# Moving the narrow fold, the last half products, the router fold and the bf16 parts in a decoder layer

## The chip, the cores and the metric

The kernel runs on one core of a Trainium2 chip. The metric is the device time in microseconds, the median of several executions.

## The reference

One decoder layer over 256 tokens of width 1024: two token mixers side by side, then routed experts, then a gated embedding. Cut to what bears on the change:

```python
xn = rms_norm(h, norm_mix[i])
proj = jnp.einsum('bsd,de->bse', xn, w_in[i])          # all projections of both mixers
gdn_qkv, gdn_z, gdn_a, gdn_b, fox_qkv, fox_f, merge = split_cols(proj, IN_SPLITS)
qkv = jax.nn.silu(causal_depthwise_conv(gdn_qkv, conv_w[i]))
log_alpha = -jnp.exp(a_log) * jax.nn.softplus(gdn_a + dt_bias)   # narrow columns: a, b, f
beta = jax.nn.sigmoid(gdn_b)
log_f = jax.nn.log_sigmoid(fox_f + fox_f_bias)         # later summed along the tokens
o_f = forgetting_attention(q_f, k_f, v_f, log_f)       # 16 heads
y_f = o_f @ w_branch_fox
h = h + (gate_a * y_a + gate_f * y_f) @ w_out
hn = rms_norm(h, norm_ffn[i])
scores = jax.nn.sigmoid(hn @ w_router)                 # 64 experts, the best 8 of each token
h = h + routed(hn, top8(scores + router_bias)) + shared_expert(hn)
h = h + sigmoid(rms_norm(h) @ w_ple_gate) * rms_norm(p @ w_ple)
```

## The kernel before

The 256 tokens are two tiles of 128. Twelve channel products (two channel tiles each) come first, then the attention projections, the delta rule, eight pairs of attention heads, the branch and output products, the second norm, the router with the shared expert, and a loop over 32 pairs of experts whose weights stream in through three slots. Each engine has its own program in order, and semaphores tie them: `filled` counts the bank writes of TensorE, `drained` the reads that free a bank. The 1024-wide square products are computed from seven half products (`product(p, k)`) instead of eight, with sums on VectorE beside them. Some half products are put between the steps of the attention heads (`BESIDE_ATTENTION`), to fill TensorE while the softmax is made on the other engines. The normed activations go to the expert loop as three bf16 parts (`hparts`), which together hold the f32 value.

Of the kernel before, what the change touches and what calls it, by code (L numbers as in the profile page):

```python
# [128 lines left out]
def program(nc, x, p, norm_mix, w_in, conv_w, a_log, dt_bias, gdn_norm, fox_f_bias, q_norm, k_norm,  # L129
# [3 lines left out]
    with ctx:  # L133
# [3 lines left out]
        def sem(name):  # L137
            return ctx.enter_context(nc.semaphore(name))
# [185 lines left out]
        hidT_filled, hidT_ready, shared_done = sem("hidT_filled"), sem("hidT_ready"), sem("shared_done")  # L324
        parts_ready, gparts_ready = sem("parts_ready"), sem("gparts_ready")
        passes_ready = sem("passes_ready")
# [105 lines left out]
        def _(sp):  # L432
# [102 lines left out]
            for n in range(NT):  # L535
                for j in range(2):
                    wait_drained(sp, f"e.{n}.{j}")
            sp.wait_ge(parts_ready, 2 * NT)
            load_down(0, slice(0, 2))
# [108 lines left out]
        def _(act):  # L648
# [16 lines left out]
            def drain(name, dst, func=ACT.Copy, cols_used=512, **kw):  # L665
                wait_filled(act, name)
                a.activation(dst, ps(name)[:, 0:cols_used] if len(dst.shape) == 2 else  # L667
                             ps(name)[:, 0:cols_used].rearrange("p (a b) -> p a b", a=dst.shape[1]), func, **kw).then_inc(drained[place[name][0]], 1)
# [165 lines left out]
            def normed_columns(n):  # L834
                for j in range(2):
                    drain(f"hT.{n}.{j}", actT[:, 4 * j:4 * j + 4, n * P:n * P + P])

            normed_columns(0)
            embedding(0, 1)
            embedding(1, 0)  # L840
            normed_columns(1)
            embedding(1, 1)
            drain("routerT", routerT, cols_used=S)
            drain("router", sg[:, :, :], ACT.Sigmoid, cols_used=P)

            for n in range(NT):
                act.wait_ge(xn_ready, NT + n + 1)
                a.activation(hparts[:, 0, n, :], hn[:, n, :], ACT.Copy).then_inc(parts_ready, 1)

# [32 lines left out]
        def _(pe):  # L882
# [34 lines left out]

            def half_product(o, lhs, rhs, fresh):

                for c in range(HC):  # L920
                    ins = t.matmul(o[:, :], lhs[:, c, :], rhs[:, c, :], start=fresh and c == 0, stop=c == HC - 1, skip_group_check=not fresh)  # L921
                return ins
# [74 lines left out]
            def beside(name):  # L997
# [8 lines left out]
                else:  # L1006
                    key_products(name)

            for c2 in range(12):
                if c2 == 0:  # L1010
                    pe.wait_ge(first_loaded, 16)
                    w = wring[0]
                else:
                    w = weights(W_QKV + c2 // 2)
                o = open_bank(f"qkv.{c2}")
                for i in range(2):
                    col = (2 * c2 + i) % 4 * P
                    for c in range(KC):
                        if c2 + i == 0 and c % 4 == 0:
                            for n in range(NT):  # L1020
                                wait_drained(pe, f"xT.{n}.{c // 4}")
                        ins = t.matmul(o[:, i * S:i * S + S], w[:, c, col:col + P], actT[:, c, :], start=(c == 0), stop=(c == KC - 1))  # L1022
                close(ins, f"qkv.{c2}")
                if c2 == 0:
                    pe.wait_ge(rows_loaded, 16 * 7)
                    transposes("cols", [rows[0:R_ALL, :]], R_ALL)
                if c2 == 0:
                    pe.wait_ge(small_loaded, 32)
                    o = open_bank("smallT")
                    for half in range(2):  # L1030
                        for q in range(4):
                            c = 4 * half + q
                            ins = t.matmul(o[32 * q:32 * q + 32, 0:S], wsm[:, c, :], actT[:, c, :], start=(half == 0), stop=(half == 1))
                    close(ins, "smallT")
                if c2 == 1:
                    wait_drained(pe, "smallT")
                    pe.wait_ge(folds_made, 1)
                    o = open_bank("small")
                    for n in range(NT):
                        ins = t.matmul(o[:, 32 * n:32 * n + 32], narrowT[:, n * P:n * P + P], fold32[:, :], start=True, stop=True)  # L1040
                    close(ins, "small")
                if c2 == 2:

                    pe.wait_ge(logs_ready, 2)
                    pe.wait_ge(consts, 6)
                    o = open_bank("cum")
                    for k, m in enumerate((tri, ones)):
                        for n in range(NT):
                            lo = 48 * k + 24 * n
                            ins = t.matmul(o[:, lo:lo + 24], m[:, :], la[:, n, :], start=True, stop=True)  # L1050
                    close(ins, "cum")
                if c2 == 3:
                    pe.wait_ge(gb_split, 1)
                    part_transposes("gbT", [gb3[:, 0]])
                if 4 <= c2 < 8:
                    spread_rows(f"gb.{c2 - 4}")
                if c2 > 3:
                    convolved(TQ_BESIDE[c2])
# [124 lines left out]
            def fillers(g):  # L1183
                for p, k in BESIDE_ATTENTION[g]:
# [4 lines left out]
                    product(p, k)  # L1189

            products(0)
            products(1)
            for g in range(8):
                if g < 6:
                    fillers(g)
# [3 lines left out]
                if g < 6:  # L1199
                    products(g + 2)  # L1200
                else:
                    fillers(g)
                name = f"pv.{g}"
# [9 lines left out]
                close(ins, name)  # L1213
            for g in range(4):
                wait_drained(pe, f"pv.{g}")
            product(YF_, 1)
            for g in range(4, 8):
# [32 lines left out]
            def normed_columns(n):  # L1250
                pe.wait_ge(xn_ready, NT + n + 1)
                for j in range(2):
                    transposes(f"hT.{n}.{j}", [hn[:, n, P * c:P * c + P] for c in range(4 * j, 4 * j + 4)])

# [15 lines left out]
            pe.wait_ge(shared_loaded, 32)  # L1270
            def shared(n, w, lo):
                o = ps(f"sh.{n}")
                for c in range(KC):
                    ins = t.matmul(o[:, lo:lo + DE], actT[:, c, n * P:n * P + P], w[:, c, :], start=(c == 0), stop=(c == KC - 1))  # L1274
                return ins
# [15 lines left out]
            open_bank("sh.0")  # L1291
            shared(0, sgw, 0)
            wait_drained(pe, "routerT")
            pe.wait_ge(folds_made, 2)
            for n in range(NT):
                ins = t.matmul(o[:, NE * n:NE * n + NE], routerT[:, n * P:n * P + P], fold64[:, :], start=True, stop=True)
            close(ins, "router")
            close(shared(0, suw, DE), "sh.0")
            pe.wait_ge(onehot_ready, 1)
# [37 lines left out]

            pe.wait_ge(parts_ready, 2 * NT)
            wait_drained(pe, "rank")
# [88 lines left out]
        def _(dve):  # L1428
# [48 lines left out]
            for c2 in range(12):  # L1477
                nm = f"qkv.{c2}"
                wait_filled(dve, nm)
                for s in range(4):  # L1480
                    for i in range(2):
# [6 lines left out]
                        else:  # L1488
# [4 lines left out]
                            else:  # L1493
                                k = step(ins)
                if c2 == 1:

# [5 lines left out]
                    seq(v.tensor_scalar(t_s, u_s, -1.0, None, ALU.mult))  # L1502
                    v.tensor_tensor(t_s, t_s, u_s, ALU.max).then_inc(logs_ready, 1)
                    dve.wait_ge(soft, 3)
                    seq(v.tensor_scalar(t_s[:, :, 0:8], u_s[:, :, 0:8], 0.0, None, ALU.max))
# [386 lines left out]
            def normed(n):  # L1892
                dve.wait_ge(rinv_made, NT + n + 1)
                v.scalar_tensor_tensor(out=hn[:, n, :].rearrange("p (c q) -> p c q", c=KC), in0=h[:, n, :].rearrange("p (q c) -> p c q", c=KC),
                                       scalar=rinv_x[1][:, n:n + 1], in1=ngain.rearrange("p (q c) -> p c q", c=KC),
                                       op0=ALU.mult, op1=ALU.mult).then_inc(xn_ready, 1)

# [12 lines left out]
            embedding(0, 1)  # L1910
            embedding(1, 0)
            embedding(1, 1)

# [16 lines left out]

            for n in range(NT):
                dve.wait_ge(parts_ready, n + 1)
                for j in range(2):
                    wait_filled(dve, f"hT.{n}.{j}")
                seq(v.tensor_tensor(hn[:, n, :], hn[:, n, :], hparts[:, 0, n, :], ALU.subtract))
            def shared_hidden(n):
# [35 lines left out]
            place_tokens(slice(0, 2))  # L1972
            for n in range(NT):
                seq(v.tensor_copy(hparts[:, 1, n, :], hn[:, n, :]))
                v.tensor_tensor(hparts[:, 2, n, :], hn[:, n, :], hparts[:, 1, n, :], ALU.subtract).then_inc(parts_ready, 1)
            shared_hidden(1)
# [130 lines left out]
```

## Time and profile before

| what | value |
|---|---|
| time, median of 3 (lowest, highest) | 930.91 us (929.65, 931.52) |
| the profiled execution: its time, its span | 931.98 us, 930.0 us |
| TensorE busy (PE) | 910.9 us, 98% of the span |
| VectorE busy (DVE) | 382.8 us, 41% |
| ScalarE busy (ACT) | 195.0 us, 21% |
| chain that ended last, by engine | PE 90%, DMA 4%, DVE 2%, ACT 2%, issue 1% |
| HBM traffic | 286 GB/s over the span, 419 to 423 GB/s in most slices of the expert loop |
| mean granted TensorE clock | 0.995 |

The span is the time from the first to the last instruction of one core. In a row of the timeline the bracket at the end gives the idle time of the engine just before the row, and what ended it. In the windows the granted clock is a share of full speed.

### The profile page before, as it was taken

What the parts mean: (1) busy time and instruction counts of PE and PEld (TensorE: products, weight loads), DVE (VectorE), ACT (ScalarE), POOL (GpSimd) and SP (SyncE); (2) the same over time, 40 slices, a digit from 0 to 9 for tenths busy, and PEclk for the clock granted to TensorE, in tenths of its full rate; (3) what the DMA queues carried; (4) which work ended last, traced back from release to release, by engine and by line L of the source; (5) the groups of instructions that cost most, each with busy time, mean ns of one, the idle gap of its engine ahead of it and who ended that gap; (6) DMA issues with size and microseconds to landing.
All of it is one profiled execution on the core that took longest, in us unless ns stands there. A gap on an engine that the chain in (4) does not pass through costs nothing.

```text
span 930.0 us, 16630 instructions
## 1 busy us (share of the span) xinstructions
PE 910.9 (98%) x7076; PEld 453.0 (49%) x7076; DVE 382.8 (41%) x808; ACT 195.0 (21%) x392; POOL 45.2 (5%) x72
## 2 busy tenths in 40 slices
PE   8999999999999999998999999999999999999998
PEld 6788755445745554455434334344344343343344
DVE  3456735954677876946111111111121121111147
ACT  2213200021427550131111111111111111111122
POOL 4011100050100000010000000000000000000000
PEclk9999999999999999999999999999999999999999
DMA  8452425563152239673999999999999999999941
GB/s 268 161 181 93 179 91 158 166 196 120 62 180 75 108 118 387 263 284 155 394 420 420 421 421 422 422 423 421 421 422 422 422 423 421 422 421 422 419 169 45
DMA packets 66028, 266.00 MB, mean 286 GB/s; under 512 B 11290, under 2 KB 13963, under 8 KB 41035
## 3 DMA queue, kind: packets, MB, share of 16 engines
q1 hardware_dynamic: 65978, 265.54, 72.4%
q8 instruction: 23, 0.38, 0.2%
q14 instruction: 11, 0.08, 0.0%
q10 hardware_dynamic: 16, 0.00, 0.0%
HBM read 263.69 MB, written 1.84 MB: 286 GB/s over the span
## 4 chain that ended last, share of the span: by engine, by line
PE 90%; DMA 4%; DVE 2%; ACT 2%; issue 1%; POOL 0%; SPq 0%; DVEq 0%; POOLq 0%; ACTq 0%
PE bank L1354 22%; PE bank L921 15%; PE bank L1372 11%; PE bank L911 9%; PE bank L1022 9%; PE bank L1334 6%; PE bank L1322 5%; DMA arena<-in_we_up 4%; PE bank L1403 2%; PE bank L898 2%; PE bank L984 2%; PE bank L1274 2%; PE bank L1361 1%; PE bank L1122 1%; PE bank L1286 1%
## 5 line engine op out<-in xcount | busy, mean ns | idle before, releaser
L1354 PE MATMUL bank<-arena 128*32 128x512 f32 x2048 | 225.7, 592 | 1.0 <-DMA arena<-in_we_up 1.0
L1354 PEld LDWEIGHTS bank<-arena 128*32 128x32 f32 x2048 | 66.7, 110 | 153.9 <-issue 152.0
L921 PE MATMUL bank<-arena 128*128 128x512 f32 x264 | 117.6, 597 | 0.0
L1372 PE MATMUL bank<-arena 128*32 128x512 f32 x1024 | 116.5, 595 | 0.0
L2000 DVE SCALAR_TENSOR_TENSOR arena<-arena,gslot,bank 128x256 f32<-128x256 f32 x32 | 15.4, 480 | 212.3 <-ACT arena L866 212.3
L1022 PE MATMUL bank<-actT,arena 128*128 128x256 f32 x384 | 88.2, 389 | 0.0
L911 PE MATMUL bank<-arena,actT 128*128 128x512 f32 x192 | 83.5, 593 | 0.0
L1022 PEld LDWEIGHTS bank<-actT,arena 128*128 128x128 f32 x384 | 74.1, 196 | 11.0 <-issue 0.8
L921 PEld LDWEIGHTS bank<-arena 128*128 128x128 f32 x264 | 48.9, 190 | 58.0 <-issue 57.9
L667 ACT ACTIVATE arena<-bank 128x512 f32<-128x512 f32 (+2 forms) x69 | 35.5, 534 | 157.0 <-PE bank L911 82.7
L866 ACT ACTIVATE arena<-bank 128x256 f32<-128x256 f32 x32 | 12.3, 384 | 259.7 <-PE bank L1354 259.7
L1334 PE MATMUL bank<-arena,actT 64*128 64x512 f32 x256 | 63.6, 615 | 0.0
L1372 PEld LDWEIGHTS bank<-arena 128*32 128x32 f32 x1024 | 30.0, 109 | 59.2 <-issue 57.4
L2003 DVE COPY arena<-bank 128x512 f32<-128x512 f32 x32 | 22.1, 692 | 88.3 <-PE bank L1322 88.3
L911 PEld LDWEIGHTS bank<-arena,actT 128*128 128x128 f32 x192 | 36.0, 190 | 43.2 <-issue 43.0
L2012 DVE COPY arena<-bank 128x512 f32<-128x512 f32 x32 | 22.1, 692 | 77.7 <-PE bank L1372 77.7
L1322 PE MATMUL bank<-onehot,arena 128*128 128x64 bf16 x1584 | 51.6, 193 | 0.0
L1322 PEld LDWEIGHTS bank<-onehot,arena 128*128 128x128 bf16 x1584 | 50.7, 98 | 0.4
L1334 PEld LDWEIGHTS bank<-arena,actT 64*128 64x128 f32 x256 | 22.0, 186 | 41.9 <-issue 41.9
L898 PE MATMUL bank<-ident,arena 128*128 128x128 f32 (+1 forms) x206 | 28.3, 278 | 6.7 <-DMA arena<-in_norm_mix 2.3
L871 ACT ACTIVATE arena<-bank 128x512 f32<-128x512 f32 x32 | 19.1, 598 | 65.6 <-PE bank L1372 65.6
L921 PE MATMUL bank<-arena,actT 128*128 128x512 f32 x72 | 32.9, 599 | 0.0
(302 smaller groups left out, 811.7 us busy)
## 6 DMA issues: line engine op xcount, KB each, us to landing
arena<-in_we_gate SPq DMA_DIRECT2D x32, 2048.0 KB, 20.3
arena<-in_we_up SPq DMA_DIRECT2D x32, 2048.0 KB, 24.8
arena<-in_we_down SPq DMA_DIRECT2D x32, 2048.0 KB, 23.1
arena<-in_w_in SPq DMA_DIRECT2D x17, 2048.0 KB, 8.2
arena<-in_w_branch_gdn SPq DMA_DIRECT2D x2, 2048.0 KB, 8.0
arena<-in_w_branch_fox SPq DMA_DIRECT2D x2, 2048.0 KB, 8.3
arena<-in_w_out SPq DMA_DIRECT2D x2, 2048.0 KB, 9.1
arena<-in_w_ple_gate SPq DMA_DIRECT2D x2, 2048.0 KB, 32.4
```

Source lines behind the costliest of these rows:

```text
L667: a.activation(dst, ps(name)[:, 0:cols_used] if len(dst.shape) == 2 else ps(name)[:, 0:cols_used].rearrange("p (a b) -> p a b", a=dst.shap ...
L871: a.activation(y[:, 0:WT], bank[4][:, :], ACT.Copy).then_inc(y_ready[0], 1)
L898: ins = t.transpose(o[0:w, i * P:i * P + rows_in], v, ident[0:rows_in, 0:rows_in])
L911: ins = t.matmul(o[:, :], lhs[:, c, n * P:n * P + P], w[:, c, :], start=(c == 0), stop=(c == KC - 1))
L921: ins = t.matmul(o[:, :], lhs[:, c, :], rhs[:, c, :], start=fresh and c == 0, stop=c == HC - 1, skip_group_check=not fresh)
L1022: ins = t.matmul(o[:, i * S:i * S + S], w[:, c, col:col + P], actT[:, c, :], start=(c == 0), stop=(c == KC - 1))
L1322: ins = t.matmul(bank[5 + half][:, c * P + n * 2 * CAP:c * P + (n + 1) * 2 * CAP], hparts[:, k, n, (4 * half + c) * P:(4 * half + c + 1) * P],
L1334: ins = t.matmul(bank[2 * n + j][:, :], spread[s][hp, :], y[hp, WT * j:WT * j + WT], start=False, stop=False, skip_group_check=True)
L1354: ins = t.matmul(bank[4][i * CAP:i * CAP + CAP, :], xg[:, c, i * CAP:i * CAP + CAP], w, start=(c == 0), stop=(c == KC - 1))
L1372: ins = t.matmul(bank[4 + j][i * CAP:i * CAP + CAP, :], hidT[:, c, i * CAP:i * CAP + CAP], d_in[s][:, i % 2, c * D + WT * j:c * D + WT * j ...
L2003: v.tensor_copy(xg[:, 4:8, :], bank[6][:, :].rearrange("p (c s) -> p c s", c=4)).then_inc(xb_ready, 1)
L2012: v.tensor_copy(y[:, WT:D], bank[5][:, :]).then_inc(y_ready[1], 1)
```

## The change

Five places move. The fold of the narrow columns (`small`) goes from behind the second channel product into its middle, and VectorE's first steps on it go from behind the second convolution to behind the first. The filler half products of the last two head pairs each move ahead by one place, and the first half product of the next branch is split around the last pair. The fold of the router goes from behind eight chunks of the first shared product to behind two. The bf16 parts: ScalarE's copies move between its embedding steps, and each tile's remaining three VectorE steps stand together, those of tile 0 ahead of the router's choice and those of tile 1 behind the first placing. The second norm writes its output in two halves of 512 columns, and the transposes wait for each half.

```diff
@@ ScalarE: copies of the first part
+            def first_part(n):
+                act.wait_ge(xn_ready, NT + 2 * n + 2)
+                a.activation(hparts[:, 0, n, :], hn[:, n, :], ACT.Copy).then_inc(first_parts, 1)
             normed_columns(0)
             embedding(0, 1)
+            first_part(0)
             embedding(1, 0)
             normed_columns(1)
             embedding(1, 1)
+            first_part(1)
             drain("routerT", routerT, cols_used=S)
             drain("router", sg[:, :, :], ACT.Sigmoid, cols_used=P)
-            for n in range(NT):
-                act.wait_ge(xn_ready, NT + n + 1)
-                a.activation(hparts[:, 0, n, :], hn[:, n, :], ACT.Copy).then_inc(parts_ready, 1)
@@ TensorE: half products can be cut, the narrow fold
-            def half_product(o, lhs, rhs, fresh):
+            def half_product(o, lhs, rhs, fresh, chunks=range(HC)):
+            def small_columns():
+                wait_drained(pe, "smallT")
+                pe.wait_ge(folds_made, 1)
+                o = open_bank("small")
+                for n in range(NT):
+                    ins = t.matmul(o[:, 32 * n:32 * n + 32], narrowT[:, n * P:n * P + P], fold32[:, :], start=True, stop=True)
+                close(ins, "small")
                         ins = t.matmul(o[:, i * S:i * S + S], w[:, c, col:col + P], actT[:, c, :], start=(c == 0), stop=(c == KC - 1))
+                    if (c2, i) == (1, 0):
+                        small_columns()
                 close(ins, f"qkv.{c2}")
-                if c2 == 1:
-                    (the same five steps of the fold)
@@ TensorE: the last heads
+            def first_chunks():
+                a00, _, _, _ = token_blocks(LEFT[YF_])
+                weights(W_PAIRED + 2 * YF_)
+                half_product(open_bank("yf.A"), a00, halves_of(YF_)[0], True, (0, 1))
             for g in range(8):
-                if g < 6:
+                if g < 7:
                     fillers(g)
                 for f in (2 * g, 2 * g + 1):
                     pe.wait_ge(sdiv, f + 1)
                     transposes(f"pT.{f}", [scores[f % 4][:, k * P:k * P + P] for k in range(3)])
                 if g < 6:
                     products(g + 2)
+                elif g == 6:
+                    fillers(7)
                 else:
-                    fillers(g)
+                    for q in range(4):
+                        wait_drained(pe, f"pv.{q}")
+                    first_chunks()
...
-            product(YF_, 1)
+            a00, _, _, _ = token_blocks(LEFT[YF_])
+            half_product(ps("yf.A"), a00, halves_of(YF_)[0], True, (2, 3)).then_inc(half_filled, 1)
@@ TensorE: second norm and router
             def normed_columns(n):
-                pe.wait_ge(xn_ready, NT + n + 1)
                 for j in range(2):
+                    pe.wait_ge(xn_ready, NT + 2 * n + j + 1)
                     transposes(f"hT.{n}.{j}", ...)
-            shared(0, sgw, 0)
+            shared(0, sgw, 0, range(0, 2))
             wait_drained(pe, "routerT")
             ... (the router's fold)
             close(ins, "router")
+            shared(0, sgw, 0, range(2, KC))
             close(shared(0, suw, DE), "sh.0")
@@ VectorE
-                if c2 == 1:
+                if c2 == 0:
                     dve.wait_ge(bias_loaded, 48)
                     ... (bias added, absolute value)
                     v.tensor_tensor(t_s, t_s, u_s, ALU.max).then_inc(logs_ready, 1)
+                if c2 == 1:
                     dve.wait_ge(soft, 3)
 def normed(n):
-    one scalar_tensor_tensor of 128x1024
+    two of 128x512, each then_inc(xn_ready, 1)
             normed(1)
             embedding(0, 1)
             embedding(1, 0)
+            def rest_of_parts(n):
+                dve.wait_ge(first_parts, n + 1)
+                dve.wait_ge(xn_ready, 3 * NT)
+                for j in range(2):
+                    wait_filled(dve, f"hT.{n}.{j}")
+                seq(v.tensor_tensor(hn[:, n, :], hn[:, n, :], hparts[:, 0, n, :], ALU.subtract))
+                seq(v.tensor_copy(hparts[:, 1, n, :], hn[:, n, :]))
+                v.tensor_tensor(hparts[:, 2, n, :], hn[:, n, :], hparts[:, 1, n, :], ALU.subtract).then_inc(parts_ready, 1)
+            rest_of_parts(0)
             embedding(1, 1)
             (the router's choice)
-            for n in range(NT):
-                ...
-                seq(v.tensor_tensor(hn[:, n, :], hn[:, n, :], hparts[:, 0, n, :], ALU.subtract))
             (ranks, passes, shared_hidden(0), gate parts)
             place_tokens(slice(0, 2))
-            for n in range(NT):
-                seq(v.tensor_copy(hparts[:, 1, n, :], hn[:, n, :]))
-                v.tensor_tensor(hparts[:, 2, n, :], hn[:, n, :], hparts[:, 1, n, :], ALU.subtract).then_inc(parts_ready, 1)
+            rest_of_parts(1)
             shared_hidden(1)
```

The waits on `parts_ready` count to 2 instead of 4.

## Rows read from the trace of the kernel before

**Rows 1.** Timeline: start, length, engine, line, operation, tiles, count; all engines, 34 to 428 us.

```profile
35.84 0.62 PE L1050 MATMUL bank<-stat,tri 128*128 128x24 f32 x4 [1.46 <-DVE stat L1510]
...
36.76 8.84 PE L1022 MATMUL bank<-actT,arena 128*128 128x256 f32 x32
...
340.94 1.00 PE L898 MATMUL bank<-ident,arena 128*128 128x128 f32 x6 [2.01 <-DVE arena L1783]
...
408.67 1.09 PE L898 MATMUL bank<-ident,arena 128*128 128x128 f32 x8 [0.53 <-DVE arena L1894]
...
421.96 2.49 DVE L1935 TENSOR_TENSOR arena<-arena 128x1024 f32<-128x1024 f32 x2
...
427.60 0.41 PE L1279 MATMUL bank<-ident,arena 128*128 128x128 f32 x2 [2.78 <-issue]
```

**Rows 2.** Windows: stretch, length, busy time of each engine, clock, DMA share, GB/s.

```profile
36.80:41.00 4.20, 4.20 (x14) 3.42 (x14) 3.92 (x15) 0.81 (x2) 0.00 (x0) 0.59 0.01 2
```

**Rows 3.** The chain that ended last, near its end: start, length, what.

```profile
845.73 35.30 DMA arena<-in_we_up
```

More of the change, by code:

```diff
@@ L324, in program @@
         hidT_filled, hidT_ready, shared_done = sem("hidT_filled"), sem("hidT_ready"), sem("shared_done")
-        parts_ready, gparts_ready = sem("parts_ready"), sem("gparts_ready")
+        first_parts, parts_ready, gparts_ready = sem("first_parts"), sem("parts_ready"), sem("gparts_ready")
         passes_ready = sem("passes_ready")
@@ L537, in _ @@
                     wait_drained(sp, f"e.{n}.{j}")
-            sp.wait_ge(parts_ready, 2 * NT)
+            sp.wait_ge(parts_ready, NT)
             load_down(0, slice(0, 2))
@@ L916, in weights @@
                 return wring[k % A_SLOTS]
-            def half_product(o, lhs, rhs, fresh):
-                for c in range(HC):
+            def half_product(o, lhs, rhs, fresh, chunks=range(HC)):
+                for c in chunks:
                     ins = t.matmul(o[:, :], lhs[:, c, :], rhs[:, c, :], start=fresh and c == 0, stop=c == HC - 1, skip_group_check=not fresh)
@@ L1034, in _ @@
                     close(ins, "smallT")
-                if c2 == 1:
-                    wait_drained(pe, "smallT")
-                    pe.wait_ge(folds_made, 1)
-                    o = open_bank("small")
-                    for n in range(NT):
-                        ins = t.matmul(o[:, 32 * n:32 * n + 32], narrowT[:, n * P:n * P + P], fold32[:, :], start=True, stop=True)
-                    close(ins, "small")
                 if c2 == 2:
@@ L1213, in _ @@
                 close(ins, name)
-            for g in range(4):
-                wait_drained(pe, f"pv.{g}")
-            product(YF_, 1)
+            a00, _, _, _ = token_blocks(LEFT[YF_])
+            half_product(ps("yf.A"), a00, halves_of(YF_)[0], True, (2, 3)).then_inc(half_filled, 1)
             for g in range(4, 8):
@@ L1270, in _, with shared @@
             pe.wait_ge(shared_loaded, 32)
-            def shared(n, w, lo):
+            def shared(n, w, lo, chunks=range(KC)):
                 o = ps(f"sh.{n}")
-                for c in range(KC):
+                for c in chunks:
                     ins = t.matmul(o[:, lo:lo + DE], actT[:, c, n * P:n * P + P], w[:, c, :], start=(c == 0), stop=(c == KC - 1))
@@ L1336, in add_to_tokens @@
                 ins.then_inc(added, 1)
-            pe.wait_ge(parts_ready, 2 * NT)
+            pe.wait_ge(parts_ready, NT)
             wait_drained(pe, "rank")
@@ L1893, in normed @@
                 dve.wait_ge(rinv_made, NT + n + 1)
-                v.scalar_tensor_tensor(out=hn[:, n, :].rearrange("p (c q) -> p c q", c=KC), in0=h[:, n, :].rearrange("p (q c) -> p c q", c=KC),
-                                       scalar=rinv_x[1][:, n:n + 1], in1=ngain.rearrange("p (q c) -> p c q", c=KC),
-                                       op0=ALU.mult, op1=ALU.mult).then_inc(xn_ready, 1)
+                for j in range(2):
+                    cs_ = slice(HC * j, HC * j + HC)
+                    v.scalar_tensor_tensor(out=hn[:, n, WT * j:WT * j + WT].rearrange("p (c q) -> p c q", c=HC),
+                                           in0=h[:, n, :].rearrange("p (q c) -> p c q", c=KC)[:, cs_, :], scalar=rinv_x[1][:, n:n + 1],
+                                           in1=ngain.rearrange("p (q c) -> p c q", c=KC)[:, cs_, :], op0=ALU.mult, op1=ALU.mult).then_inc(xn_ready, 1)
             wait_filled(dve, "wo.B")
@@ L1911, in _ @@
             embedding(1, 0)
+            def rest_of_parts(n):
+                dve.wait_ge(first_parts, n + 1)
+                dve.wait_ge(xn_ready, 3 * NT)
+                for j in range(2):
+                    wait_filled(dve, f"hT.{n}.{j}")
[3 more added lines that the diff above has]
+            rest_of_parts(0)
             embedding(1, 1)
@@ L1929, in _ @@
                 seq(v.tensor_scalar(gates[:, n, :], gates[:, n, :], gsum[:, n, 1:2], ROUTED_SCALE, ALU.mult, ALU.mult))
-            for n in range(NT):
-                dve.wait_ge(parts_ready, n + 1)
-                for j in range(2):
-                    wait_filled(dve, f"hT.{n}.{j}")
-                seq(v.tensor_tensor(hn[:, n, :], hn[:, n, :], hparts[:, 0, n, :], ALU.subtract))
             def shared_hidden(n):
@@ L1972, in _ @@
             place_tokens(slice(0, 2))
-            for n in range(NT):
-                seq(v.tensor_copy(hparts[:, 1, n, :], hn[:, n, :]))
-                v.tensor_tensor(hparts[:, 2, n, :], hn[:, n, :], hparts[:, 1, n, :], ALU.subtract).then_inc(parts_ready, 1)
+            rest_of_parts(1)
             shared_hidden(1)
```

## The prediction

> TensorE bounds the kernel up to the expert loop; in the loop it and the stream of expert weights run level. The change removes four stops of TensorE ahead of the loop.
>
> The narrow fold: TensorE stood 1.46 us before the cumulative sums, whose inputs come through VectorE and ScalarE from that fold [rows 1]. Folding half a product earlier and starting the logarithms one channel product sooner gives that chain about 7 us more, so the stop goes. The product behind it took 8.84 us [rows 1], with the granted clock at 0.59 for 4.2 us [rows 2]: 0.41 x 4.2 = 1.7 us lost, which should go with the stop. Sum 3.1 us.
>
> The last heads: TensorE waited 2.01 us for the divided scores of head pair 6 [rows 1]. A half product of 3.6 us now stands in front of them, and two chunks (1.7 us) suffice to cover the drain of the last transposes. 1.9 us.
>
> Second norm and router: the halves take most of the 0.53 us stop [rows 1]. The router fold two chunks in brings the top-k choice about 2.5 us forward, and the two subtractions of 2.49 us leave the place between choice and rank [rows 1], so the rank chain starts when the rank product ends and the 2.78 us stop before the shared columns closes [rows 1]. Together 3.2 us. The same bf16 work still lies on VectorE, but where TensorE is ahead of it only by work that does not need it.
>
> The loop ends on a landing weight [rows 3]. The first of the waiting expert loads goes out when the second shared product is filled, which moves forward as much as the loop does, so both limits shift and I expect the gain to survive: 3.1 + 1.9 + 3.2 = 8.2 us.
>
> The strongest way to the other side: parts on VectorE delay the router's choice and the weight stream stays where it was, so that nothing above survives the loop and a new wait makes it 933 us.
>
> I predict 922.8 us, between 920.8 and 925.8; faster by over 0.2% 0.93, within 0.2% 0.05, slower 0.02.

## The result, and the profile after

The changed kernel took 921.32 us (median of 4; 920.02 to 922.23) against 931.21 us for the kernel before (median of 4, one execution more than in the table before the change): 9.9 us less, a ratio of 0.9894 with a 95% interval of 0.9878 to 0.9909. The profiled execution has a span of 918.2 us, against 930.0 us; it was the shortest of the four, and the profiled one of before was among the longest, so its 11.8 us overstate the gain.

The timeline of the changed kernel, at the places of [rows 1] (start, length, engine, line, operation, tiles, count, and in brackets the idle time of the engine before):

```profile
32.90 0.52 PE L1055 MATMUL bank<-stat,tri 128*128 128x24 f32 x4
...
33.71 7.15 PE L1032 MATMUL bank<-actT,arena 128*128 128x256 f32 x32
...
337.38 0.82 PE L900 MATMUL bank<-ident,arena 128*128 128x128 f32 x6
338.03 3.60 PE L923 MATMUL bank<-arena 128*128 128x512 f32 x8
...
401.67 0.65 PE L900 MATMUL bank<-ident,arena 128*128 128x128 f32 x4 [0.41 <-DVE arena L1911]
...
402.74 1.20 DVE L1935 TENSOR_TENSOR arena<-arena 128x1024 f32<-128x1024 f32 x1
...
407.97 0.23 DVE L1944 TENSOR_TENSOR wsm<-wsm,rbias 128x64 f32<-128x64 f32 x1 [1.44 <-ACT wsm L667]
...
414.03 0.29 DVE L1966 TENSOR_SCALAR posx<-bank 128x128 f32<-128x128 f32 x1 [1.88 <-PE bank L1316]
...
417.21 0.38 PE L1292 MATMUL bank<-ident,arena 128*128 128x128 f32 x2
```

Three of TensorE's four stops have no bracket any more: the cumulative sums (1.46 us before), the transposes of head pair 6 (2.01 us) and the shared columns (2.78 us). The fourth, in the second norm, is 0.41 us where it was 0.53 us. VectorE now waits 1.88 us for the rank product; before, TensorE waited for VectorE there. The profile names no engine for that stop of 2.78 us ("issue"), but the shared columns that began at 427.60 us read what this step of VectorE, standing behind the rank steps in its program, had finished writing 0.24 us before:

```profile
426.95 0.41 DVE L1939 TENSOR_TENSOR arena<-arena,bank 128x256 f32<-128x256 f32 x1
```

The window of [rows 2], in the changed kernel; the third value from the end is the granted clock, and it is full (1.00) where it was 0.59:

```profile
36.80:41.00 4.20, 4.20 (x21) 3.37 (x19) 1.58 (x10) 0.38 (x1) 0.00 (x0) 1.00 0.00 0
```

What TensorE still waited for in the whole changed kernel (us in total, times, longest):

```profile
PE bank L900 <- DMA arena<-in_norm_mix: 2.6, 1, 2.6
PE bank L900 <- DVE arena L1465: 1.5, 2, 1.0
PE bank L1404 <- issue: 0.9, 1, 0.9
PE bank L1411 <- DVE h L2048: 0.7, 1, 0.7
PE bank L1032 <- DVE actT L1470: 0.4, 1, 0.4
PE bank L900 <- DVE arena L1911: 0.4, 1, 0.4
PE bank L1225 <- ACT arena L667: 0.4, 1, 0.4
```

No row names a weight load: in this execution the chain that ended last runs through TensorE where [rows 3] has 35.30 us of a landing weight. Its last pair of experts starts without a wait:

```profile
855.41 6.87 PE bank L1368 x64
...
869.60 6.87 PE bank L1368 x64
```

Start of the same work in both traces, in order, shows where the 11.8 us arose:

| TensorE starts | before, us | after, us | shift |
|---|---|---|---|
| second channel product | 19.85 | 18.54 | -1.31 |
| cumulative sums | 35.84 | 32.90 | -2.94 |
| fifth channel product | 45.69 | 40.96 | -4.73 |
| probabilities times values, head pair 5 | 338.05 | 333.03 | -5.02 |
| transposes behind the branch product | 375.30 | 368.12 | -7.18 |
| transposes of the second norm | 403.62 | 396.13 | -7.49 |
| rank product | 420.75 | 413.31 | -7.44 |
| shared columns of tile 0 | 427.60 | 417.21 | -10.39 |
| expert loop | 440.02 | 429.61 | -10.41 |
| last additions to the tokens | 896.51 | 884.65 | -11.86 |

Of these steps, 1.6 us lie at the fold's stop and 1.8 us in the stretch behind it (1.7 us of them in the product, 8.84 against 7.15 us), 2.2 us at the heads, 0.3 us at the norm and 2.95 us between rank and shared columns. The first 1.3 us and the 1.45 us inside the expert loop lie where the change does nothing. The opening lost its time to a low clock (last section), and the loop to a wait for weights (end of the experiments).

### The profile page after: what moved, and what is told of

Its sections match the earlier page's. It is cut to its first block, busy times and chain, and to the rows that moved or that the text cites. A ratio compares the mean times of both kernels' runs of the same rounds, so it can differ in the third digit from the quotient of the medians.

```text
span 918.2 us, 16634 instructions
## 1 busy us (share of the span) xinstructions
PE 906.4 (99%) x7076; PEld 450.6 (49%) x7076; DVE 382.7 (42%) x810; ACT 195.0 (21%) x392; POOL 46.1 (5%) x72
## 4 chain that ended last, share of the span: by engine, by line
PE 95%; DVE 2%; ACT 1%; issue 1%; DMA 0%; POOL 0%; SPq 0%; DVEq 0%; POOLq 0%; ACTq 0%
PE bank L1368 24%; PE bank L923 15%; PE bank L1386 12%; PE bank L1032 9%; PE bank L913 9%; PE bank L1348 7%; PE bank L1336 5%; PE bank L1417 2%; PE bank L900 2%; PE bank L986 2%; PE bank L1287 2%; PE bank L1375 1%; PE bank L1127 1%; PE bank L1299 1%; PE bank L1225 1%
## 5 line engine op out<-in xcount | busy, mean ns | idle before, releaser
L1032 PE MATMUL bank<-actT,arena 128*128 128x256 f32 x384 | 85.3, 380 | 0.4 <-DVE actT L1470 0.4
L1032 PEld LDWEIGHTS bank<-actT,arena 128*128 128x128 f32 x384 | 72.0, 190 | 10.4 <-issue 1.1
```

## The experiments

Each kernel is the changed one with something put back. The changed kernel itself was measured apart from them, so a difference to its 921.32 us compares different jobs; the kernel before, measured in all three jobs, took 931.21, 931.33 and 930.78 us.

**The narrow fold put back.** The fold and VectorE's first steps on it return to their old places:

```diff
-                    if (c2, i) == (1, 0):
-                        small_columns()
                 close(ins, f"qkv.{c2}")
...
+                if c2 == 1:
+                    small_columns()
...
-                if c2 == 0:
+                if c2 == 1:
                     dve.wait_ge(bias_loaded, 48)
```

> The changed kernel with the narrow fold put back behind the second channel product, all else as changed. Theory (the stop and the clock that falls behind it): a stop of about 1.4 us returns before the cumulative sums and the product behind them takes about 8.8 us instead of 7.15 us, so 3.1 us above the changed kernel, 924.4 us. Rival (the low clock in that product was chance and the stop alone counts): 922.8 us, with the product at 7.15 us. Up to the fold this program is that of the kernel before, so it also shows whether the low clock of the opening (1.2 us of the first product in the profiled run of before) belongs to the program or to the single execution.

Measured: 923.42 us (median of 4; ratio to before 0.9925, interval 0.9908 to 0.9942), 2.1 us above the changed kernel. TensorE's timeline in its trace:

```profile
34.48 0.62 PE L1055 MATMUL bank<-stat,tri 128*128 128x24 f32 x4 [1.46 <-DVE stat L1525]
34.95 0.60 PE L1055 MATMUL bank<-stat,ones 128*128 128x24 f32 x4
35.39 7.15 PE L1032 MATMUL bank<-actT,arena 128*128 128x256 f32 x32
```

The stop is back to the hundredth, but the product behind it takes 7.15 us: the clock did not fall. The first channel product too took 7.14 us here, from the same program that took 8.34 us in the profiled execution of before. So neither low clock has to follow from the program; the theory that the stop always brings it falls for this execution. The time itself lies between the two forecasts of 922.8 and 924.4 us, and two of the four executions had a mean clock of 0.997 and 0.998, so in those the clock may have fallen somewhere.

**Only the bf16 parts put back.**

```diff
             embedding(0, 1)
-            first_part(0)
             embedding(1, 0)
...
-            first_part(1)
             drain("routerT", routerT, cols_used=S)
             drain("router", sg[:, :, :], ACT.Sigmoid, cols_used=P)
+            for n in range(NT):
+                first_part(n)
...
-            rest_of_parts(0)
             embedding(1, 1)
...
+            for n in range(NT):
+                ... (the waits)
+                seq(v.tensor_tensor(hn[:, n, :], hn[:, n, :], hparts[:, 0, n, :], ALU.subtract))
...
             wait_filled(dve, "rank")
...
             place_tokens(slice(0, 2))
-            rest_of_parts(1)
+            for n in range(NT):
+                seq(v.tensor_copy(hparts[:, 1, n, :], hn[:, n, :]))
+                v.tensor_tensor(hparts[:, 2, n, :], hn[:, n, :], hparts[:, 1, n, :], ALU.subtract).then_inc(parts_ready, 1)
```

> The changed kernel with only the bf16 parts put back (ScalarE's copies behind the router's sigmoid, VectorE's subtractions between choice and rank, casts behind the first placing). Theory (the parts and the early router fold each hide the same 2.8 us stop, so one of them is enough): VectorE waits 1.9 us for the rank in the changed kernel, the 2.5 us of subtractions fill that wait, the rank steps start some 0.4 us later, of which 0.3 us was slack: at most 0.5 us lost, 921.3 to 921.8 us. Rival (the parts are the reason that the stop closed): 2.5 us and more, 923.8 us.

Measured: 921.63 us (median of 4; 0.9906, 0.9884 to 0.9928). VectorE's timeline, and the wait of TensorE that returned:

```profile
412.55 2.49 DVE L1963 TENSOR_TENSOR arena<-arena 128x1024 f32<-128x1024 f32 x2
415.07 0.29 DVE L1971 TENSOR_SCALAR posx<-bank 128x128 f32<-128x128 f32 x1
...
418.17 0.41 PE L1292 MATMUL bank<-ident,arena 128*128 128x128 f32 x2 [0.43 <-issue]
```

The 2.49 us of subtractions stand where VectorE would otherwise wait for the rank, and the stop is 0.43 us.

**Only the router fold put back.**

```diff
-            shared(0, sgw, 0, range(0, 2))
+            shared(0, sgw, 0)
...
-            shared(0, sgw, 0, range(2, KC))
```

> The changed kernel with only the router fold put back behind all eight chunks of the first shared product. Theory (either move alone is enough): the choice ends about 2.6 us later, at the time when the rank product lands, the rank steps start some 0.5 us later than in the changed kernel: 0.2 to 0.5 us lost, 921.5 to 921.8 us. Rival (the early router fold is the reason that the stop closed): 2.5 us, 923.8 us.

Measured: 921.60 us (median of 4; 0.9898, 0.9881 to 0.9914). The choice starts late, and still the stop is small:

```profile
410.56 0.23 DVE L1943 TENSOR_TENSOR wsm<-wsm,rbias 128x64 f32<-128x64 f32 x1 [3.78 <-ACT wsm L667]
...
414.77 0.29 DVE L1965 TENSOR_SCALAR posx<-bank 128x128 f32<-128x128 f32 x1
...
417.85 0.41 PE L1292 MATMUL bank<-ident,arena 128*128 128x128 f32 x2 [0.23 <-issue]
```

**Both put back.** The two edits above together.

> The changed kernel with both the bf16 parts and the router fold put back. Theory (the two cover the same stop, and it takes both undone to open it): a stop of 2.7 to 3.0 us before the shared columns, 924.2 us. Rival (each has its own share of the stop): the sum of the two losses measured with one of them put back.

Measured: 925.13 us (median of 4; 0.9944, 0.9927 to 0.9961), 3.8 us above the changed kernel, where the two alone cost 0.3 us each.

```profile
414.67 2.49 DVE L1962 TENSOR_TENSOR arena<-arena 128x1024 f32<-128x1024 f32 x2
417.19 0.29 DVE L1970 TENSOR_SCALAR posx<-bank 128x128 f32<-128x128 f32 x1
...
420.27 0.41 PE L1292 MATMUL bank<-ident,arena 128*128 128x128 f32 x2 [2.75 <-issue]
```

Now the late choice and the subtractions stand in a row, the rank steps start at 417.19 us although the rank product began at 413.46 us, and the stop is whole. The rival of separate shares falls: either move closes most of the stop. Of the 3.8 us the stop is 2.75 us; the mean clock of these executions was also lower (0.9978, table below).

**Only the half products of the last heads put back.**

```diff
-                if g < 7:
+                if g < 6:
                     fillers(g)
...
-                elif g == 6:
-                    fillers(7)
                 else:
...
-                    first_chunks()
+                    fillers(g)
...
+            product(YF_, 1)
```

> The changed kernel with only the half products of the last heads put back. Theory (TensorE's stop is paid at its full length): a stop of 2.0 us returns in front of the transposes of head pair 6, and the time rises by 2.1 us, 923.5 us, a little more where the granted clock also falls behind the stop. Rival (work behind the heads, on VectorE or in the weight stream, swallows it): under 922.2 us, with waits elsewhere shortened.

Measured: 923.46 us (median of 6; 0.9921, 0.9906 to 0.9936), 2.1 us above the changed kernel, with executions from 922.24 to 925.04 us; the stop at its place, in TensorE's timeline:

```profile
334.05 0.88 PE L1221 MATMUL bank<-arena 128*64 128x128 f32 x12
336.94 1.00 PE L900 MATMUL bank<-ident,arena 128*128 128x128 f32 x6 [2.01 <-DVE arena L1795]
```

**All four put back**, so that only the norm in halves is left of the change. This run was to tell whether the stops alone make up the gain.

> The changed kernel with the narrow fold, the half products of the heads, the bf16 parts and the router fold all put back; of the change only the norm in halves stays. Theory (all the gain is the stops, and the granted clock that they draw down in some executions): the four stops return, 1.5 + 2.0 + 0.3 + 2.8 us and together 6.6 us, and the mean granted clock falls from 0.999 to about 0.996, as in all eight executions of the kernel before, which is 2.5 to 3 us more: 930.5 us. Rival (the stops alone count, and the lower clock of the kernel before has another source): 928.1 us with the clock at 0.999.

Measured: 930.60 us (median of 12), a ratio of 1.0002 (0.9990 to 1.0013) to the kernel before, which took 930.78 us in the same job. The four moves are the whole gain; the halves alone show no gain within this interval. The granted clock of the single executions tells the rest:

| kernel | executions | mean of their granted clocks | range |
|---|---|---|---|
| before (the two jobs of these experiments) | 24 | 0.9965 | 0.994 to 1.0 |
| all four put back | 12 | 0.9968 | 0.995 to 1.0 |
| parts and router fold back | 4 | 0.9978 | 0.996 to 0.999 |
| fold back | 4 | 0.9988 | 0.997 to 1.0 |
| heads back | 6 | 0.9992 | 0.998 to 1.0 |
| changed | 4 | 0.9995 | 0.998 to 1.0 |

In that job four of 17 executions of the kernel before had a clock of 0.999 or 1.0, and took 927.9 to 928.9 us (mean 928.45); the other 13, at 0.994 to 0.996, took 930.2 to 932.7 us. The kernel with all four put back behaves alike: 926.98 us at a clock of 1.0, 928.96 and 929.34 us for the two at 0.998, and 930.2 to 932.3 us for the nine executions at 0.997 and below. Its profiled execution was the one at 1.0, and TensorE's waits in it show the four stops at the lengths of [rows 1], with 0.4 us for the norm:

```profile
PE bank L1289 <- issue: 2.8, 1, 2.8
...
PE bank L900 <- DVE arena L1794: 2.0, 1, 2.0
...
PE bank L1055 <- DVE stat L1521: 1.5, 1, 1.5
...
PE bank L900 <- DVE arena L1907: 0.4, 1, 0.4
```

The theory holds, in that the time and the clock of before came back together with the stops; its rival, 928.1 us with a clock of 0.999, describes only the few executions at 0.998 and above.

The 1.45 us inside the loop are not the change's. The loop, from its first product to the last additions, took 456.5 us before and 455.0 us after, but 456.7 us with the fold back and 455.2 us with all four back. What differs is mainly a wait for the stream of weights at the end. It is in the trace with the fold back, for one:

```profile
PE bank L1368 <- DMA arena<-in_we_up: 1.2, 2, 0.7
```

With all four back there is none. It comes and goes between executions.

## Why the prediction was right

The main cause of the 9.9 us is that TensorE no longer stops at three places ahead of the expert loop, and that its granted clock no longer falls in most executions. Before, it stood 1.46 us ahead of the cumulative sums, 2.01 us at the transposes of head pair 6 and 2.78 us ahead of the shared columns. With the narrow fold, the last half products, the bf16 parts and the router fold all put back, the kernel took 930.60 us, the time of before (930.78 us in that job); with those four moves it took 921.32 us. Split by the clock of single executions: at a clock of 0.999 or 1.0 the kernel before took 928.45 us on average (four executions) and the changed one 921.06 us (three), so about 7.4 us are removed stops and the rest, about 2.5 us, is clock. The split is good to about 1 us, because executions at full clock still spread by 1 to 2 us. The traces of the kernel with the four moves put back and of the changed one, both at a clock of 1.0 and without a wait for weights in the loop, differ by 6.9 us (spans of 925.1 and 918.2 us).

- *Range and direction.* 922.8 us was forecast, with 920.8 to 925.8 us; 921.32 us was measured. The sum was 8.2 us, 1.7 us too small.
- *The stops, 6.5 us.* They were read from the rows at nearly full size, which was right and a little too small. Between the traces of before and after the fold's stop gave 1.6 us, the heads 2.2 us (1.9 forecast), norm and router together 3.2 us (3.2 forecast): 7.0 us, beside the 6.9 to 7.4 us at full clock. The heads put back alone cost 2.1 us, the fold put back alone 2.1 us, parts and router fold together 3.8 us; these hold some clock beside the stop.
- *The fold's chain, "about 7 us more".* The chain of VectorE and ScalarE behind the fold did begin 7.6 us earlier (30.32 to 22.75 us, 1.3 us of it from the opening), but its last step before the cumulative sums came only 5.1 us earlier (35.60 to 30.49 us), because VectorE's last steps now stand behind a whole convolution. The stop closed all the same, with 2.2 us to spare: the step ended at 30.68 us and TensorE reached the sums at 32.90 us.
- *The clock, 1.7 us, the weakest step.* About 2.5 us were lost to it, and not where the sum put them. The prediction tied one low clock (0.59 over 4.2 us in the profiled execution) to the one stop ahead of it, and let it go with that stop. With the fold put back alone the same 1.46 us stop stood in the trace and the product behind it ran at a full clock, 7.15 us. The loss goes with the program that has all its stops, and not with every execution: 20 of 24 executions of before had a mean clock of 0.994 to 0.997, and its medians in the two jobs (930.78 and 931.33 us) are 2.3 and 2.9 us above the four at full clock. With one stop put back the mean clock lay between 0.9978 and 0.9992, with all four at 0.9968, without them at 0.9995. That the sum held a clock term at all hung on the one profiled execution: read from one of the four of 24 at full clock, the same rows would have given 6.5 us. The three separate losses (2.1 + 2.1 + 3.8 = 8.0 us) fall short of the 9.3 us of all four together, though executions of one kernel spread by 2 us and more, which leaves that difference uncertain.
- *Parts and router fold, "together 3.2 us".* The sum was right, but the two moves, each of which lets VectorE start its rank steps earlier, were taken as two steps of one gain. Either alone closes most of the stop before the shared columns: with the parts put back 0.43 us of it returned and the kernel took 921.63 us, with the router fold put back 0.23 us and 921.60 us, with both 2.75 us and 925.13 us. The changed kernel shows why: VectorE waits 1.88 us there for the rank, room in which most of either fits, of the later choice (2.3 us, counted from the router's product ahead of it) or of the 2.49 us of subtractions.
- *The second norm.* The halves were to take most of a 0.53 us stop. They brought the first tile's transposes forward by 0.3 us; at the second tile they gained nothing. From the first tile's transposes to the last embedding product it was 5.98 us before and 6.03 us after, since the second half still ends the wait (0.41 us).
- *The weight stream.* It was right that the stream moves with the loop: the first of the waiting expert loads went out 10.42 us earlier (431.54 to 421.12 us), the loop began 10.41 us earlier, and the gain survived. That the chain ended on a landing weight was a matter of the execution: the wait is 0 to 1.2 us in the eight traced executions of the kernels with and without the moves, in no order with them.

The Trainium skill, in "TensorE: Matmul & The Clock Gate", Part 1, says of a kernel's start that the same kernel meets the clock gate at another phase in each run, so that its number of slow matmuls varies, and advises not to fit a particular count. The executions here vary likewise, and not only at the start: the kernel before had mean clocks from 0.994 to 1.0. The page counts the penalty of the first ramp as under 1% of a typical span; the loss here, which is not only a first ramp, was about 2.5 us of 931 us, 0.3%.

What stays open is where the clock fell in the executions without a trace, which stop draws it down most, and why it fell in some executions and not in others. Only one traced execution, that of before, shows it fall ahead of the tail, once behind the fold's stop and once in the opening.

## What to carry to other kernels

Where one engine is busy 98% of the span, the idle brackets of its few stops add up almost one for one (6.78 us of brackets here, 6.9 to 7.4 us gained at full clock), but two moves that serve the same stop must be tried with each one undone: here the earlier router fold or the moved bf16 parts alone left only 0.23 or 0.43 us of a stop of 2.78 us. Take the granted clock of several executions before a low clock in the trace is booked as a cost of one stop, because a single profile shows one draw. A gain ahead of a stream of loads survived here, where the event that releases the stream moved as well (10.42 us earlier, the loop 10.41 us).

## What the runs showed of the hardware

TensorE's clock differed between executions of one program on one chip: of 17 executions of the kernel before, 13 had a mean granted clock of 0.994 to 0.996 and four of 0.999 or 1.0. In the profiled execution of before it fell in the opening, where the same instructions ran at full clock in the changed kernel. Windows of the kernel before (the clock is the third value from the end; 0.50 is 1.2 GHz of 2.4):

```profile
9.00:10.50 1.50, 1.47 (x9) 1.10 (x9) 1.35 (x3) 0.00 (x0) 1.07 (x7) 0.67 1.10 349
10.50:12.00 1.50, 1.50 (x4) 1.23 (x5) 0.44 (x1) 1.14 (x4) 1.50 (x2) 0.50 1.64 186
12.00:14.00 2.00, 2.00 (x9) 1.69 (x8) 0.00 (x0) 0.00 (x0) 2.00 (x2) 0.77 0.40 14
```

The same window of the changed kernel:

```profile
10.50:12.00 1.50, 1.50 (x8) 1.32 (x9) 0.32 (x1) 0.68 (x3) 1.50 (x2) 1.00 1.54 182
```

Ahead of that fall TensorE had run 16 transposes of the identity and then the transposes of the first norm with stops of 1.25 and 0.45 us, and in the changed kernel 1.01 and 0.45 us. The stops do not decide it: with the bf16 parts alone put back, which changes nothing so early in the program, they were again 1.25 and 0.45 us, the clock stayed at 1.00 and the product took 7.15 us. The fall cost the first channel product 1.2 us (8.34 against 7.14 us). Nor did length decide later on: in the same execution of before the clock stayed at 1.00 around the stops of 2.01 and 2.78 us, and fell behind the one of 1.46 us. The product behind that stop took 8.84 us there, and 7.15 us behind the same stop in two other traced executions, with the fold alone and with all four moves put back.
